# Second attention of a two-block layer stack: order of head steps, linear-attention steps and weight splits, with 7 zero products in place of 36

**Profiler page.** The page is one execution under the profiler, slowest core; times in us unless marked ns, Lnnn a source line. Parts: engine busy times, 40 slices in busy tenths (PEclk is TensorE's granted clock), DMA queues, the critical chain, the costliest instruction groups (busy, mean ns, idle before and its releaser), DMA issues.

```text
span 1644.5 us, 30069 instructions
## 1 busy us (share of the span) xinstructions
PE 1336.7 (81%) x12966; PEld 1012.9 (62%) x12966; DVE 540.2 (33%) x908; ACT 441.2 (27%) x752; POOL 61.1 (4%) x83
## 2 busy tenths in 40 slices
PE   8999999999999999999676666676667667666665
PEld 8989999877999989886443443343344334334332
DVE  6666555766555578442000000000000000000001
ACT  5354443544434356421110110110111011011011
POOL 3000000001000016000000000000000000000000
PEclk9999999999999999899977988888888889889988
DMA  9555553533555544479999999999999999999997
GB/s 352 191 176 179 179 201 127 173 130 102 202 188 175 188 154 180 154 319 389 427 427 427 428 429 429 428 428 428 429 429 428 428 428 429 429 428 428 428 429 313
DMA packets 45789, 519.53 MB, mean 316 GB/s; under 512 B 5535, under 2 KB 5796, under 8 KB 8228
## 3 DMA queue, kind: packets, MB, share of 16 engines
q1 hardware_dynamic: 44496, 517.12, 77.5%
q0 software_dynamic: 1040, 1.52, 0.4%
q10 hardware_dynamic: 196, 0.08, 0.0%
HBM read 517.65 MB, written 1.05 MB: 315 GB/s over the span
## 4 chain that ended last, share of the span: by engine, by line
DMA 46%; PE 46%; DVE 4%; ACT 2%; issue 1%; another core or an unknown queue 0%; SPq 0%; POOL 0%; DVEq 0%; ACTq 0%
DMA ring<-in_moe_units 43%; PE ps L265 11%; PE ps L267 11%; PE ps L266 11%; PE ps L2062 6%; DMA kept_slot<-in_moe_units 3%; DVE w_split L230 1%; PE ps L272 1%; PE ps L2071 1%; ACT w_split L226 1%; PE ps L2085 0%; DVE xT_lo L512 0%; PE ps L432 0%; PE ps L2105 0%; PE ps L1645 0%
## 5 line engine op out<-in xcount | busy, mean ns | idle before, releaser
L2062 PE MATMUL ps<-ring,work 128*32 128x256 f32 x2944 | 203.5, 423 | 100.3 <-DMA ring<-in_moe_units 100.2
L265 PE MATMUL ps<-xT_hi,w_split 128*128 128x256 f32 x960 | 269.5, 281 | 1.4 <-DVE xT_lo L512 1.4
L230 DVE TENSOR_TENSOR w_split<-ring,w_split 128x2048 fp32r<-128x2048 f32 (+2 forms) x105 | 237.2, 2261 | 97.6 <-ACT w_split L226 96.4
L266 PE MATMUL ps<-xT_lo,w_split 128*128 128x256 f32 x960 | 268.0, 279 | 0.0
L267 PE MATMUL ps<-xT_hi,w_split 128*128 128x256 f32 x960 | 267.9, 279 | 0.0
L2263 DVE TENSOR_TENSOR work<-ps,work 128x128 f32<-128x128 f32 x64 | 18.7, 292 | 747.3 <-ACT work L2187 747.3
L226 ACT ACTIVATE w_split<-ring 128x2048 fp32r<-128x2048 f32 (+2 forms) x109 | 203.7, 1871 | 153.1 <-PE ps L267 153.0
L2071 PE MATMUL ps<-ring,work 128*32 128x256 f32 x1888 | 138.5, 441 | 107.4 <-DMA ring<-in_moe_units 107.4
L2062 PEld LDWEIGHTS ps<-ring,work 128*32 128x32 f32 x2944 | 98.5, 119 | 195.0 <-issue 80.3
L265 PEld LDWEIGHTS ps<-xT_hi,w_split 128*128 128x128 f32 x960 | 180.2, 188 | 3.2 <-issue 2.2
L267 PEld LDWEIGHTS ps<-xT_hi,w_split 128*128 128x128 f32 x960 | 180.4, 188 | 0.0
(11 more groups left out here) (343 smaller groups left out, 1559.1 us busy)
## 6 DMA issues: line engine op xcount, KB each, us to landing
ring<-in_moe_units SPq DMA_DIRECT2D x150, 2048.0 KB, 27.1
ring<-in_ffn_units SPq DMA_DIRECT2D x66, 1024.0 KB, 4.9
x_slots<-in_moe_units SPq DMA_DIRECT2D x32, 2048.0 KB, 26.4
ring<-in_conv_units SPq DMA_DIRECT2D x15, 1024.0 KB, 12.0
work<-in_moe_units SPq DMA_DIRECT2D x6, 2048.0 KB, 16.3
ring<-in_win_units SPq DMA_DIRECT2D x9, 1024.0 KB, 4.8
kept_slot<-in_moe_units SPq DMA_DIRECT2D x3, 2048.0 KB, 20.7
ring<-in_wo_units SPq DMA_DIRECT2D x4, 1024.0 KB, 5.5
```

The costliest lines, as they stand in the source:

```text
L230: dve.tensor_tensor(w_split[:, u % SPLIT, 1, 0:n], raw[:, u % RAW, 0:n], w_split[:, u % SPLIT, 0, 0:n].bitcast(F32), ALU.subtract).then_in ...
L265: pe.matmul(out_ap, stat_hi, mov_hi, start=first, stop=False, skip_group_check=True)
L266: pe.matmul(out_ap, stat_hi, mov_lo, start=False, stop=False, skip_group_check=True)
L2062: last = pe.matmul(ps[CAP * j:CAP * j + CAP, b, 0:BLK], xstat[:, 4 * half + k, CAP * lane:CAP * lane + CAP], w[:, k, j // 2, BLK * (j % 2) ...
```

**Old kernel.**

| what | value |
|---|---|
| time, median of 3 | 1642.33 us |
| the profiled execution: its time / its span | 1646.3 us / 1644.5 us |
| TensorE matmul busy | 1336.7 us (81%) |
| VectorE busy | 540.2 us (33%) |
| ScalarE busy | 441.2 us (27%) |
| DMA, mean over the span | 316 GB/s |
| chain that ended last: DMA / TensorE / VectorE / ScalarE | 46% / 46% / 4% / 2% |
| attention loop, first VectorE maximum to first product of `w_out` | 654.08 to 699.75 us |
| first products of the experts on the chain | 740.18 us |

**Reference program.**

```python
def gla_chunked(q, k, v, log_a):                  # 4 chunks of 64 tokens
    ...
    scores = jnp.einsum('bhncd,bhnsd->bhncs', qf * jnp.exp(b - b_ref), kf * jnp.exp(b_ref - b))
    scores = jnp.where(mask, scores, 0.0)
    o_intra = jnp.einsum('bhncs,bhnse->bhnce', scores, vf)
    chunk_kv = jnp.einsum('bhncd,bhnce->bhnde', kf * jnp.exp(b_last - b), vf)
    ...                                           # states: scan over the chunks
    o_inter = jnp.einsum('bhncd,bhnde->bhnce', qf * jnp.exp(b), states)
    return (o_intra + o_inter)...

def gqa_group(q, k, v, ...):
    ...
    def attend(qb):
        s = jnp.einsum('bkgqd,bksd->bkgqs', qb, kh).astype(jnp.float32)
        p = jax.nn.softmax(s, axis=-1).astype(vh.dtype)
        return jnp.einsum('bkgqs,bksd->bkgqd', p, vh)
    ...
    return rms_norm_2(o, out_gain)

def second_block(...):
        ...
        o_gla = gla_group(...)                    # rms norm over o_f + o_b, times silu(g)
        o_att = gqa_group(...)
        mixed = jnp.concatenate([o_gla, o_att], axis=-1)
        h = h + mixed @ w_out[l]
        h = h + hier_moe(rms_norm_2(h, norm2_gain[l]), ...)
```

**Modification.**

`gqa_pe` (TensorE), `gqa_act` (ScalarE) and `gqa_dve` (VectorE) are edited. TensorE issues the scores of heads 0 and 1 at the start and then those of head t + 1 in turn t, behind the exponentials of head t - 1 and ahead of that head's transposes. The zero products become 2 ahead of the loop and 5 in turn 7. The linear attention's own and past products go from turn 3 to turn 4 and its output transposes from turn 7 to turn 8, before the weighted sum; on VectorE the masking, the states and the splits go to later heads, and the gated output behind the loop; on ScalarE the copy of the past products goes from turn 3, after the copy of the probabilities, to turn 5, before it, and the splits go to turn 4 and behind the output operand.

```diff
@@ -1611,49 +1611,58 @@
     P_BANK, O_BANK, OG_BANK, ON_BANK = 2, 3, 4, 0
 
     def gqa_pe(pe):
+        def scores(t):
+            c, par = slot(t)
+            rows = slice(64 * par, 64 * par + 64)
+            for tt in range(TT):
+                last = pe.matmul(bank(t % 2, T, T * tt), xw(QT, 1024)[rows, T * c + P * tt:T * c + P * tt + P],
+                                 work[rows, KT:KT + T], start=True, stop=True, skip_group_check=True)
+            last.then_inc(s("ascores"), 1)
+
+        def turned(v):
+            if v:
+                pe.wait_ge(s("apt_read"), v)
+            for kk in range(TT):
+                for tt in range(TT):
+                    last = pe.transpose(bank(P_BANK, P, T * kk + P * tt), xw(PB2 + 512 * (v % 2) + T * tt + P * kk, P), ident)
+            last.then_inc(s("aprobs_T"), 1)
+
+        def weighted(v):
+            pe.wait_ge(s("apt_read"), v + 1)
+            if v == 4:
+                pe.wait_ge(s("oa"), 1)
+            for tt in range(TT):
+                for kk in range(TT):
+                    last = pe.matmul(bank(O_BANK, AD, T * tt + AD * (v % 4)), xw(PT2 + 512 * (v % 2) + T * kk + P * tt, P),
+                                     wk(AV + P * kk + AD * (v // 4), AD), start=kk == 0, stop=kk == 1, skip_group_check=True)
+            last.then_inc(s("aatt"), 1)
+
         pe.wait_ge(s("akt"), 1)
-        for t in range(AH + 2):
-            if t < AH:
-                c, par = slot(t)
-                rows = slice(64 * par, 64 * par + 64)
-                if t >= 2:
-                    pe.wait_ge(s("aexps"), t - 1)
-                for tt in range(TT):
-                    last = pe.matmul(bank(t % 2, T, T * tt), xw(QT, 1024)[rows, T * c + P * tt:T * c + P * tt + P],
-                                     work[rows, KT:KT + T], start=True, stop=True, skip_group_check=True)
-                last.then_inc(s("ascores"), 1)
-            if t == 0:
-                keep_busy(pe, 4, P_BANK)
-                gla_scores_pe(pe)
-            if 1 <= t <= AH:
-                v = t - 1
-                if v:
-                    pe.wait_ge(s("apt_read"), v)
-                keep_busy(pe, 4, P_BANK)
-                pe.wait_ge(s("aexps"), v + 1)
-                for kk in range(TT):
-                    for tt in range(TT):
-                        last = pe.transpose(bank(P_BANK, P, T * kk + P * tt), xw(PB2 + 512 * (v % 2) + T * tt + P * kk, P), ident)
-                last.then_inc(s("aprobs_T"), 1)
+        scores(0)
+        scores(1)
+        gla_scores_pe(pe)
+        keep_busy(pe, 2, P_BANK)
+        for t in range(1, AH + 2):
+            if t == 7:
+                pe.wait_ge(s("apt_read"), t - 1)
+                keep_busy(pe, 5, P_BANK)
+            if t <= AH:
+                pe.wait_ge(s("aexps"), t)
+            if t + 1 < AH:
+                scores(t + 1)
+            if t <= AH:
+                turned(t - 1)
+            if t == AH:
+                gla_out_pe(pe)
             if t >= 2:
-                v = t - 2
-                pe.wait_ge(s("apt_read"), v + 1)
-                if v == 4:
-                    pe.wait_ge(s("oa"), 1)
-                for tt in range(TT):
-                    for kk in range(TT):
-                        last = pe.matmul(bank(O_BANK, AD, T * tt + AD * (v % 4)), xw(PT2 + 512 * (v % 2) + T * kk + P * tt, P),
-                                         wk(AV + P * kk + AD * (v // 4), AD), start=kk == 0, stop=kk == 1, skip_group_check=True)
-                last.then_inc(s("aatt"), 1)
+                weighted(t - 2)
             if t == 1:
                 gla_keys_pe(pe)
             if t == 2:
                 gla_kv_pe(pe)
-            if t == 3:
+            if t == 4:
                 gla_own_pe(pe)
                 gla_past_pe(pe)
-            if t == 7:
-                gla_out_pe(pe)
 
         def w_out(q):
             by_token(pe, U_WOUT + q, ACC, xT, [2 * q, 2 * q + 1], 2, D, 512, q == 0, q == 3,
@@ -1685,6 +1694,9 @@
                                           bias=small[:, m + tt:m + tt + 1], scale=AD ** -0.5,
                                           accum_out=small[:, m + 2 + tt:m + 3 + tt])
                 last.then_inc(s("aexps"), 1)
+            if t == 5:
+                act.wait_ge(*mark("past", 1))
+                act.activation(blk(0), ps[:, 6:8, :].rearrange("p b n -> p (b n)"), ACT.Copy).then_inc(s("past_read"), 1)
             if t >= 1:
                 v = t - 1
                 act.wait_ge(s("aprobs_T"), v + 1)
@@ -1694,18 +1706,15 @@
             if t == 1:
                 act.wait_ge(*mark("kl_T", 1))
                 act.activation(blk(6), ps[:, 4:6, :].rearrange("p b n -> p (b n)"), ACT.Copy).then_inc(s("klt"), 1)
+            if t == 4:
                 ahead_hi(act, U_WIN + 8)
-            if t == 3:
-                act.wait_ge(*mark("past", 1))
-                act.activation(blk(0), ps[:, 6:8, :].rearrange("p b n -> p (b n)"), ACT.Copy).then_inc(s("past_read"), 1)
-            if t == 4:
+            if t == 5:
                 act.wait_ge(*mark("osum", 1))
                 for q in range(8):
                     last = act.activation(wk(A[2] + P * q, P), wk(OSUM + P * q, P), ACT.Square, accum_out=small[:, 64 + q:65 + q])
                 last.then_inc(s("all_ssq"), 1)
-            if t == 5:
-                ahead_hi(act, U_WIN + 9)
         operand_act(act, "og", "og_T", [(OG_BANK, 2), (OG_BANK + 1, 2)], lambda k: col("gla_out"), xT)
+        ahead_hi(act, U_WIN + 9)
         act.wait_ge(s("oa"), 2)
         for tt in range(TT):
             last = act.activation(wk(A[2] + 512 * tt, 512), xw(OA + 512 * tt, 512), ACT.Square, accum_out=small[:, 164 + tt:165 + tt])
@@ -1730,26 +1739,24 @@
             dve.wait_ge(s("ascores"), t + 1)
             dve_step(dve, dve.tensor_reduce(small[:, 210 + 2 * t:212 + 2 * t], bank(t % 2).rearrange("p (t n) -> p t n", t=2), AX, ALU.max))
             dve.tensor_scalar(small[:, m:m + 2], small[:, 210 + 2 * t:212 + 2 * t], -(AD ** -0.5), None, ALU.mult).then_inc(s("amax"), 1)
-            if t == 0:
+            if t == 1:
                 gla_masked_dve(dve)
-            if t == 1:
-                ahead_lo(dve, U_WIN + 7)
             if t == 3:
-                ahead_lo(dve, U_WIN + 8)
-            if t == 2:
                 gla_states_dve(dve)
             if t == 4:
+                ahead_lo(dve, U_WIN + 7)
+            if t == 5:
+                ahead_lo(dve, U_WIN + 8)
                 gla_sum_dve(dve)
-            if t == 5:
+            if t == 6:
                 weighted(0)
-                dve.wait_ge(*mark("g_ssq", 1))
-                dve.tensor_scalar(small[:, 72:80], small[:, 64:72], 1.0 / DV, EPS, ALU.mult, ALU.add).then_inc(s("all_mean"), 1)
-            if t == 6:
-                dve.wait_ge(*mark("g_rstd", 1))
-                for q in range(8):
-                    last = dve.scalar_tensor_tensor(wk(OG + P * q, P), wk(OSUM + P * q, P), small[:, 80 + q:81 + q],
-                                                    wk(SG + P * q, P), ALU.mult, ALU.mult)
-                last.then_inc(s("og"), 1)
+        dve.wait_ge(*mark("g_ssq", 1))
+        dve.tensor_scalar(small[:, 72:80], small[:, 64:72], 1.0 / DV, EPS, ALU.mult, ALU.add).then_inc(s("all_mean"), 1)
+        dve.wait_ge(*mark("g_rstd", 1))
+        for q in range(8):
+            last = dve.scalar_tensor_tensor(wk(OG + P * q, P), wk(OSUM + P * q, P), small[:, 80 + q:81 + q],
+                                            wk(SG + P * q, P), ALU.mult, ALU.mult)
+        last.then_inc(s("og"), 1)
         operand_dve(dve, "og", [(OG_BANK, 2), (OG_BANK + 1, 2)], lambda k: col("gla_out"), xT)
         weighted(1)
         ahead_lo(dve, U_WIN + 9)
```

**Estimate beforehand.** TensorE was taken to bound the loop's second half, half clock to slow its first; 8.7 us from zero products plus about 7 from clock, less 5 to 6 for waits, net about 10, gave 1632.5 us, range 1627 to 1640.

**Outcome.** Change in run time: -0.51%.

The kernel after takes 1633.99 us (median, 1633.32 to 1635.22) against 1642.33 us before (1640.15 to 1646.94): a ratio of 0.9949, with a 95% interval from 0.9936 to 0.9962, so 8.3 us or 0.51% faster. Both numbers are medians of 5 executions. The profiled execution of after took 1633.71 us (span 1631.9 us).

The account below looks back on a forecast made before the run.

Parts of the forecast that it names:

- TensorE bounds the late heads at 3.46 us each: Second half of the attention loop: TensorE is the limit, one head takes 3.46 us, four zero products 1.20 us of it.
- 29 zero products at 0.30 us each are 8.7 us: Attention loop: removing 29 zero products saves 8.7 us, nearly all on the path to the output projection.
- The clock gives back about 7 us: First half of the loop, 661 to 675: scores ahead shrink idle time; if the clock holds, about 7 us return.
- 5 to 6 us off for VectorE's splits, states and masking: VectorE limits some heads: splits, states and masking between the maxima cannot hide, gated output moves behind the loop; costs 5 to 6 us.
- All of it reaches the end: Expert stream: refills start only when first expert products free slots, behind attention, so the net of about 10 us reaches the end.
- The strongest way to the other side: Loop from 661 on: without zero products half clock stretches 24 us of products to 48, giving 1651 us; slower had chance 0.09.
- The sum of about 10 us: Whole kernel: net of zero products (8.7 us) and clock (about 7 us) less VectorE waits (5 to 6 us).

**Why the kernel became faster, and where the prediction was right and wrong.**

The kernel became 8.3 us faster (1642.33 to 1633.99), and in the traces 6.7 us of this is a shorter attention loop in the second block: 34.2 us, against 40.9 in an execution of before at its median. In the old order much of the zero products' time stood where TensorE had nothing else ready. The new order puts the scores of a second head there, and the new places take VectorE's masking off the path, so that the zero products could go without waits and half clock taking their place in full. Both halves are needed. The zero products cut from 36 to 7 in the old order gave nothing that can be told from noise (1643.37 us against 1641.98, ratio 1.0005, interval 0.9992 to 1.0018). The new order and places with all 36 gave 3.8 us (1638.22 against 1641.98). Together they gave 8.3. With the 7 zero products and the new places but no scores ahead the kernel was no faster than before (1644.37 us, ratio 1.0012): behind a wait of 1.05 us TensorE was granted half clock (1.2 of 2.4 GHz) for some 24 us.

What gave how much, by the loop from the first maximum to the output projection (from a trace each): the kernel before took 40.9 us in an execution at its median and 45.7 in one of 1646.3 us; with the early wait filled by six more zero products, at full clock throughout, 39.4; in the new order and places with 36 zero products, also at full clock, 37.4; after, 34.2. So order and places are worth about 2 us at equal clock (0.8 of them at the end, where TensorE waits 0.50 us for the projection's operand rather than 1.32), the clock 1.5 us against the execution at the median and 6.3 against the longer one, and the zero products 3.2 us.

The prediction, 1632.5 us in a range from 1627 to 1640, point by point:

- *TensorE bounds the late heads at 3.46 us each, with four zero products in every one.* Right. Without them a head takes 2.48 us where nothing waits.
- *29 zero products at 0.30 us each are 8.7 us, nearly all on the path.* The term is too large, twice over. The 0.30 us is a quarter of the length of four (1.20), but the next product starts 1.03 us after the first of them (688.45 to 689.48), and a head became 0.98 us shorter: each takes about 0.25 us of the path, which makes 29 of them about 7 us (an estimate). And of these only half came out: 3.5 us in the old order (loop 45.7 to 42.2, both with the long stretch at half clock) and 3.2 in the new (37.4 to 34.2). In the old order TensorE's waits ahead of transposes and zero products grew from 1.7 to 4.6 us. In the new order, which waited for 0.5 us only while it had 36, the loop after has waits of 1.2, 1.0, 0.5 and 0.3 us and 3.4 us at half clock, which costs about 1.7 us (half of 3.4, an estimate).
- *The clock gives back about 7 us.* Sized by a profile that was not an execution at the median. The long stretch at half clock (661 to 675) came with a loop 4.8 us longer between two executions of the unchanged kernel (45.7 and 40.9). The execution at the median has a short stretch of 3.4 us, and the kernel after still has one as short. Against the median this term is near zero within the loop.
- *5 to 6 us off for VectorE's splits, states and masking, which cannot hide.* Too large as well, and the masking has the wrong sign. Before, the masking (3.15 us) stood between the first two maxima and lay on the chain that ended last; after, it lies behind both maxima and is off that chain. TensorE's waits within the loop after come to 2.4 us, against 1.7 before. That the linear attention's steps and the splits stand at later heads is itself a part of the gain: with them at their old places and all else new the kernel took 1639.79 us.
- *All of it reaches the end.* Right: the first refill of the expert stream comes 42.36 us behind the first projection product before and after, and from there to the end it is 902.4 and 903.0 us.
- *The strongest way to the other side, half clock through the rest of the loop.* It did not happen after the change. It came for 24 us, late in the loop, in the kernel without the scores ahead.

The sum of about 10 us was near 8.3 by luck in its sizes: an overstated gain from zero products and clock met an overstated price for waits. The direction and the way to the end stood on rows; the sizes of the three terms did not come out.

The Trainium skill, page "TensorE: Matmul & The Clock Gate", section "HAM oscillation — how this bites in real kernels", tells of a kernel in which a wait for DMA cuts the products in every pass and the clock falls back each time, and it advises a loop order that does more products together ahead of such a wait. The traces agree in kind, with waits for ScalarE instead: a wait of 1.68 us was followed by 3.4 to 14 us at half clock, and the same kernel with that wait filled by six zero products stayed at full.

Not settled: against the execution of before at its median, the trace of after starts its loop 1.9 us earlier (652.32 against 654.22), has a loop 6.7 us shorter, and takes 0.3 us longer from there to the end, which is the whole difference of 8.3 us between these two spans (1640.2 and 1631.9). The 1.9 us come from the first attention, where the traces of before show 3.4 us at half clock (near 361) and that of after does not. The code there is the same, and the kernel before with its wait filled, whose first difference comes only in the second attention, shows full clock there too and starts its loop at 652.26. So neither the new order nor the fewer zero products is needed for this part, and why it comes and goes was not found. It also means that a part of the 2.2 us of the filled wait may come from there, and of the 3.8 us of the new order with 36 zero products, whose trace starts the loop at 652.14; in the loops alone these two save 1.5 and 3.5 us.

**What to carry to other kernels.**

Products with zeros that keep TensorE's clock up are not free where TensorE is the limit, but here taking them out paid only once real work stood where they stood. So first issue a second independent item ahead (here the scores of head t + 1), move long VectorE steps behind the maxima that feed the exponentials, and then remove the zero products, leaving a few where a wait remains. Price such a product by how much later the next one starts, and not by its own length. Read a clock term from more than one execution before sizing it: one trace of this kernel showed a stretch of 14 us at half clock and another 3.4 us.

**What the runs showed of the hardware.**

- Waits of TensorE of 1.0 to 1.9 us (1.05, 1.16, 1.68, 1.89) were followed by half clock in the loop. Others of the same size (1.00, and 1.16 in two other kernels) were followed by full clock, as was the wait of 1.3 us ahead of the projection in every trace that has it. So the length of such a wait does not tell by itself whether the clock falls. In the new order with 36 zero products no wait was above 0.5 us and the clock did not fall.
- How long half clock lasts behind the same wait differs between executions of one kernel: 3.4 us and about 14 us behind 1.68 us.
- With that wait filled by six zero products the loop stayed at full clock in the trace, and the whole kernel took 2.2 us less (1639.93 against 1642.10), of which the loop shows 1.5 us.
- Four zero products of 128 x 512 took 1.20 us at full clock and 2.07 us at half, and at full clock the next product started 1.03 us after the first of them.
